# Decays of long halves made by ScalarE from the middle as a bias, the delta net's norms put ahead of the values' silu, and more unread products in the forgetting attention

### Which function is being tuned?

```python
diff = b[:, :, :, None] - b[:, :, None, :]
decay = jnp.exp(jnp.where(mask, diff, 0.0))
att = jnp.einsum('bnthk,bntshk,bnshk->bnhts', q, decay, k)
```

```python
qkv = jax.nn.silu(causal_depthwise_conv(qkv, conv_w))
q, k, v = jnp.split(qkv, [H * GDN_DK, 2 * H * GDN_DK], axis=-1)
q = l2norm(q) * GDN_DK ** -0.5
k = l2norm(k)
```

### What was edited?

In `hgrn_attention` the order of the halves becomes 0, 128, 1, 2, 64, 4, 8, 32, 16 (0 is the diagonal). For 128, 64 and 32 the decays are made by ScalarE alone, one activation for each half, head and direction, with the middle as bias (`minus` holds its negative): 16, 32 and 64 activations. For m = 1 the decay to the middle is one on the near side, so only the far side is made, and the keys are copied. GpSimd keeps m = 2, 4, 8 and 16. The diagonal's product stays in its banks, the products of halves of 64 (64x64 blocks now) are put beside it in the same banks, and one masked copy takes both. In `gdn` the norms of queries and keys run five units earlier, and the silu of the values comes after them. In `fox_attention` `fill` has four products in place of two, in four steps in place of three.

```diff
+    both[:, LEVELS - 1] += both[:, LEVELS]
...
+    levels = [0, P, 1, 2, P // 2, 4, 8, 32, 16]
+    by_bias, by_pool = (P, P // 2, 32), [2, 4, 8, 16]
+    bank_of = {0: 0, P // 2: 0, P: 1, 1: 2, 2: 3, 4: 1, 8: 2, 32: 3, 16: 1}
+    bank_free = {4: 1, 8: 2, 32: 3, 16: 5}
+    taken = [P, 1, 2, P // 2, 4, 8, 32, 16]
...
         def _(pool):
-            for j in range(2, steps):
-                if j >= 4:
-                    pool.wait_ge(s.scaled, j - 2)
-                differences(pool, j).then_inc(s.apart, 1)
+            for m in by_pool:
+                if at[m] >= 3:
+                    pool.wait_ge(s.scaled, at[m] - 2)
+                for d in range(2):
+                    near_apart(pool, m, d)
+                    last = far_apart(pool, m, d)
+                last.then_inc(s.apart, 1)
...
-                act.activation(dif[:, j % 3, :, :, :], dif[:, j % 3, :, :, :], ACT.Exp).then_inc(s.decayed, 1)
+                if m in by_bias:
+                    if n >= 3:
+                        act.wait_ge(s.scaled, n - 2)
+                    act.wait_ge(s.middles, 1)
+                    for d in range(2):
+                        for h in range(HG_HEADS):
+                            for block_at in range(0, SEQ, 2 * m):
+                                mid = block_at + (m - 1 if d == 0 else m)
+                                c = first_middle[m] + block_at // (2 * m)
+                                for side in range(2):
+                                    cols = slice(block_at + side * m, block_at + (side + 1) * m)
+                                    near = side == d
+                                    last = act.activation(dif[:, n % 3, d, h, cols], bc[:, d, h, cols], ACT.Exp, scale=-1.0 if near else 1.0,
+                                                          bias=bc[:, d, h, mid:mid + 1] if near else minus[:, d, h, c:c + 1])
+                    last.then_inc(s.decayed, 1)
...
+                else:
+                    act.wait_ge(s.apart, by_pool.index(m) + 1)
+                    act.activation(dif[:, n % 3, :, :, :], dif[:, n % 3, :, :, :], ACT.Exp).then_inc(s.decayed, 1)
...
+                    if m == 1:
+                        dve.tensor_copy(halves(ks, m, d), halves(key[:, d, :, :], m, d))
...
-            differences(dve, 1).then_inc(s.first_apart, 1)
+            for m in by_bias:
+                for d in range(2):
+                    c = first_middle[m]
+                    last = dve.tensor_scalar(minus[:, d, :, c:c + SEQ // (2 * m)].unsqueeze(3), middle(d, m), -1.0, None, ALU.mult)
+            last.then_inc(s.middles, 1)
+            for d in range(2):
+                last = far_apart(dve, 1, d)
+            last.then_inc(s.neighbours, 1)
             factors(0)
-            for j in range(1, steps):
-                factors(j)
-                take(j - 1)
-            take(steps - 1)
+            for n in range(1, NS):
+                factors(n)
+                if levels[n - 1] != 0:
+                    take(levels[n - 1])
+            take(levels[NS - 1])
...
-                if 1 <= n <= 3:
-                    fill(k, pe, 2, BANKS - 1)
+                if 1 <= n <= 4:
+                    fill(k, pe, 4, BANKS - 1)
...
-                for n in range(0, total_qk, 2):
-                    yield 31 + n // 2
+                    if j == 10:
+                        for n in (0, 2):
+                            yield 26 + n // 2
+                            normed(n)
+                for n in range(4, total_qk, 2):
+                    yield 26 + n // 2
+                    normed(n)
...
+                yield 23
+                squares(NH - 1)
+                load_tables(act)
+                for n in range(total_qk + 1):
+                    yield 24 + n // 2
+                    root(n)
+                    if n in (1, 5):
+                        last_tap(10 + n // 5)
+                for j in range(NH, 12):
+                    yield 28 + j // 2
+                    silu(j)
...
-                    yield 28 + n // 2
+                    yield 23 + n // 2
```

More of the change, by code:

```diff
@@ L826, in hgrn_attention @@
 def hgrn_attention(k, q, key, bc, att):
-    with ExitStack() as es, stage(k, "attend", "first_apart apart decayed scaled scored took") as (block, s):
+    levels = [0, P, 1, 2, P // 2, 4, 8, 32, 16]
[3 more added lines that the diff above has]
+    taken = [P, 1, 2, P // 2, 4, 8, 32, 16]
+    NS = len(levels)
+    at = {m: n for n, m in enumerate(levels)}
+    with ExitStack() as es, stage(k, "attend", "middles neighbours apart decayed scaled scored took") as (block, s):
         dif = sbuf(k, es, "dif", [P, 3, 2, HG_HEADS, SEQ])
@@ L834, in hgrn_attention @@
         qh = sbuf(k, es, "qh", [P, 2, HG_HEADS, SEQ])
-        steps = LEVELS + 2
+        minus = sbuf(k, es, "minus", [P, 2, HG_HEADS, 7])
         shape = lambda m: [P, HG_HEADS, SEQ // (2 * m), m]
[L838 to L847, removed]
+        first_middle = {P: 0, P // 2: 1, 32: 3}
@@ new lines, in middle, with far_apart, near_apart @@
+        def middle(d, m):
+            b = bc[:, d, :, :]
+            return halves(b, m, 0)[:, :, :, m - 1:m] if d == 0 else halves(b, m, 1)[:, :, :, 0:1]
+        def far_apart(eng, m, d):
+            far = 1 - d
+            return eng.tensor_tensor(halves(dif[:, at[m] % 3, d, :, :], m, far), halves(bc[:, d, :, :], m, far), middle(d, m).broadcast_to(shape(m)), ALU.subtract)
+        def near_apart(eng, m, d):
+            return eng.tensor_tensor(halves(dif[:, at[m] % 3, d, :, :], m, d), middle(d, m).broadcast_to(shape(m)), halves(bc[:, d, :, :], m, d), ALU.subtract)
@@ L856, in _ @@
         @block.scalar
         def _(act):
-            for j in range(1, steps):
-                if j == 1:
-                    act.wait_ge(s.first_apart, 1)
-                else:
-                    act.wait_ge(s.apart, j - 1)
-                act.activation(dif[:, j % 3, :, :, :], dif[:, j % 3, :, :, :], ACT.Exp).then_inc(s.decayed, 1)
+            for n, m in enumerate(levels):
+                if m == 0:
+                    continue
+                if m in by_bias:
[13 more added lines that the diff above has]
+                    last.then_inc(s.decayed, 1)
+                elif m == 1:
+                    act.wait_ge(s.neighbours, 1)
+                    for d in range(2):
+                        part = halves(dif[:, n % 3, d, :, :], m, 1 - d)
+                        last = act.activation(part, part, ACT.Exp)
+                    last.then_inc(s.decayed, 1)
+                else:
+                    act.wait_ge(s.apart, by_pool.index(m) + 1)
+                    act.activation(dif[:, n % 3, :, :, :], dif[:, n % 3, :, :, :], ACT.Exp).then_inc(s.decayed, 1)
@@ L865, in _, with factors @@
         @block.vector
         def _(dve):
[L867 to L871, removed]
+            def factors(n):
+                m = levels[n]
+                if n >= 2:
+                    dve.wait_ge(s.scored, n - 1)
+                ks, qs = kh[:, n % 2, :, :], qh[:, n % 2, :, :]
+                if m == 0:
                     dve.tensor_tensor(ks, key[:, 0, :, :], key[:, 1, :, :], ALU.add)
@@ L874, in factors @@
                     return
[L875 to L880, removed]
@@ L881, in factors @@
-                dve.tensor_tensor(halves(qs, m, 0), halves(q, m, 0), halves(back, m, 0), ALU.mult).then_inc(s.scaled, 1)
-            def take(j):
-                dve.wait_ge(s.scored, j + 1)
+                dve.wait_ge(s.decayed, n)
+                for d in range(2):
+                    if m == 1:
+                        dve.tensor_copy(halves(ks, m, d), halves(key[:, d, :, :], m, d))
+                    else:
+                        dve.tensor_tensor(halves(ks, m, d), halves(key[:, d, :, :], m, d), halves(dif[:, n % 3, d, :, :], m, d), ALU.mult)
@@ L885, in take @@
+                for d in range(2):
+                    last = dve.tensor_tensor(halves(qs, m, 1 - d), halves(q, m, 1 - d), halves(dif[:, n % 3, d, :, :], m, 1 - d), ALU.mult)
+                last.then_inc(s.scaled, 1)
+            def take(m):
+                dve.wait_ge(s.scored, at[m] + 1)
                 for i in range(2):
-                    data = k.bank[2 * (j % 2) + i][:, :].rearrange("p (h t) -> p h t", h=HG_HEADS)
+                    data = k.bank[2 * bank_of[m] + i][:, :].rearrange("p (h t) -> p h t", h=HG_HEADS)
@@ L887, in take @@
                     own = att[:, i, :, i * P:(i + 1) * P]
-                    if j == 0:
+                    if m == P:
+                        last = dve.tensor_copy(att[:, i, :, (1 - i) * P:(2 - i) * P], data)
+                    elif m == 1:
                         last = dve.tensor_copy(own, data)
-                    elif j == steps - 1:
-                        last = dve.tensor_copy(att[:, i, :, (1 - i) * P:(2 - i) * P], data)
                     else:
-                        mask = k.both[:, j - 1, :].unsqueeze(1).broadcast_to([P, HG_HEADS, P])
```

(75 more changed lines are left out.)

### What did one profiled run look like?

How to read it: one execution, slowest core, us unless ns; L and a number is a source line. 1 busy time by engine, 2 the same in 40 slices (tenths; PEclk the granted TensorE clock), 3 DMA queues, 4 the chain that set the end, 5 groups by cost and what they waited for, 6 DMA issues and landing times. The chain is left out here.

```text
span 4760.0 us, 57738 instructions
## 1 busy us (share of the span) xinstructions
PE 3996.3 (84%) x20807; PEld 2891.0 (61%) x20807; DVE 2996.5 (63%) x6030; ACT 1931.2 (41%) x4199; POOL 1042.0 (22%) x950
## 2 busy tenths in 40 slices
PE   7895787777777777796877777799989998999999
PEld 3684663233233232395732222689989997998899
DVE  7548556676666676567666665556566573564565
ACT  7632223333333333452433333454434353444553
POOL 0006214344444444204144444000010003000000
PEclk9997899999999999997999999999999998999999
DMA  9420139999999999640699999315524540254244
GB/s 376 164 86 1 54 138 421 421 420 416 417 412 418 417 414 415 276 138 23 235 421 421 421 416 414 119 62 172 159 99 144 160 160 7 72 167 150 84 151 151
DMA packets 205741, 1143.69 MB, mean 240 GB/s; under 512 B 24064, under 2 KB 25600, under 8 KB 106640
## 3 DMA queue, kind: packets, MB, share of 16 engines
q0 software_dynamic: 110592, 805.36, 40.9%
q1 hardware_dynamic: 94864, 334.65, 20.7%
HBM read 1138.87 MB, written 1.05 MB: 239 GB/s over the span
## 5 line engine op out<-in xcount | busy, mean ns | idle before, releaser
L1347 PE MATMUL bank<-rows,diag 128*128 128x512 f32 x2304 | 1087.3, 617 | 369.6 <-ACT diag L1406 369.6
L415 PE MATMUL bank<-x_high,w_high 128*128 128x272 f32 (+3 forms) x3560 | 1102.4, 310 | 22.9 <-DVE x_low L500 20.2
L415 PE MATMUL bank<-x_high,w_low 128*128 128x272 f32 (+3 forms) x3560 | 1084.1, 305 | 0.0
L415 PE MATMUL bank<-x_low,w_high 128*128 128x272 f32 (+3 forms) x3560 | 1081.7, 304 | 0.0
L1347 PEld LDWEIGHTS bank<-rows,diag 128*128 128x128 f32 x2304 | 424.8, 194 | 1025.3 <-ACT diag L1406 587.1
L1453 DVE CUSTOM_DVE_ANT_0 junk<-rows,hT 128x1024 f32<-128x1024 f32 x576 | 705.6, 1225 | 408.7 <-DMA rows<-in_peer_uv,expert 404.4
L442 ACT CAST w_high<-ring 128x1024 fp32r<-128x1024 f32 (+2 forms) x541 | 555.1, 1029 | 882.4 <-PE bank L415 869.1
L1303 POOL DMA_INDIRECT rows<-in_peer_uv,expert x576 | 615.8, 1069 | 1111.6 <-PE bank L1347 807.2
L485 DVE TENSOR_TENSOR w_low<-ring,w_high 128x1024 fp32r<-128x1024 f32 (+2 forms) x541 | 647.5, 1199 | 324.2 <-ACT w_high L442 322.7
L415 PEld LDWEIGHTS bank<-x_high,w_high 128*128 128x128 f32 (+1 forms) x3560 | 673.3, 189 | 65.3 <-DVE x_low L500 24.8
L415 PEld LDWEIGHTS bank<-x_low,w_high 128*128 128x128 f32 (+1 forms) x3560 | 674.4, 189 | 22.6
(11 more groups left out here) (396 smaller groups left out, 4812.8 us busy)
## 6 DMA issues: line engine op xcount, KB each, us to landing
ring<-in_w_gate_up SPq DMA_DIRECT2D x176, 512.0 KB, 3.5
ring<-in_w_mod SPq DMA_DIRECT2D x96, 512.0 KB, 5.4
ring<-in_w_in SPq DMA_DIRECT2D x64, 512.0 KB, 3.5
ring<-in_fox_w_in SPq DMA_DIRECT2D x64, 512.0 KB, 3.5
ring<-in_w_down SPq DMA_DIRECT2D x64, 512.0 KB, 3.4
ring<-in_peer_wq SPq DMA_DIRECT2D x32, 512.0 KB, 3.5
ring<-in_gdn_w_in SPq DMA_DIRECT2D x32, 512.0 KB, 4.0
ring<-in_w_down SPq DMA_DIRECT2D x32, 384.0 KB, 3.6
```

Source lines behind the costliest of these rows:

```text
L415: last = pe.matmul(k.bank[c % outs_banks][0:m, 0:nt], w[:, slot, cols], xx[:, t, t0:t0 + nt], start=(t == 0 and n_pass == 0), stop=(t == K ...
L1347: last = pe.matmul(k.bank[2 * (i % 2) + half][:, :], diag[:, n % 4, :], slot(n)[:, D + half * 512:D + (half + 1) * 512], start=(e == 0), s ...
```

### What were the times without the change?

| What | us |
|---|---|
| Median of three runs (lowest, highest) | 4783.97 (4783.88, 4794.37) |
| The profiled execution's own time | 4761.84 |
| Its span | 4760.0 |
| TensorE busy in the span | 3996.3 (84%) |
| VectorE busy | 2996.5 (63%) |
| ScalarE busy | 1931.2 (41%) |
| GpSimd busy | 1042.0 (22%) |
| Window 2158 to 2222, the third pass of the decayed attention: VectorE, GpSimd, ScalarE busy | 61.94, 43.42, 16.23 |
| One `fill` of two unread products in the forgetting attention (four instructions on TensorE) | 1.22 |

### What was expected?

The prediction took VectorE to bound the decayed attention before the change and ScalarE after it. Its terms summed as 4784 - 24 - 4 + 1 = 4757 us, between 4737 and 4778.

### What happened to the run time?

Faster: a run takes 0.67% less time than it did.

The changed kernel took 4745.11 us (median of 4 runs, 4737.74 to 4751.06), beside 4784.68 us of the kernel before in 4 runs: a ratio of 0.9933, 95% interval 0.9905 to 0.996. That is faster, by 19 to 45 us, and 4745.11 lies 12 us under the forecast of 4757.

A forecast was written before the change was run, and what follows sets the result against it.

The forecast's parts named there:

- The bound: Decayed attention: VectorE sets the pace, with nearly all of the third pass's 56.2 us being VectorE work.
- One reading beside it: Decayed attention: the seven steps whose differences GpSimd makes cost over 6 us each, the last two under 4.
- The size of the attention's gain: Decayed attention: a pass falls to 48 us, 8 us less, 24 us in all three passes.
- ScalarE as the pacer of a pass: Decayed attention: ScalarE becomes pacer, with 36 us work, about 4 waits, 8 from last decay to last eviction.
- ScalarE's price: Decayed attention: 112 small activations a pass, at 0.20 us fixed plus 0.8 ns a column, together 27 us.
- the way to a slower kernel: Decayed attention: small activations not overlapping at 0.35 us each add some 14 us a pass, about 4799 us; slower: 0.06.
- the eviction and VectorE's first step: Decayed attention: one eviction saved and VectorE's own first step cut to two subtractions; no separate size given.
- The delta net's term: Delta net's projection: most of the norms' 8 us tail goes, silu and TensorE stalls remain, 4 us gained.
- The unread products' term: Forgetting attention: additional unread products cost under 1 us in each of two passes, counted as 1 us more.
- its largest term: Decayed attention: 8 us less in each of three passes, 24 us in all.

### Why the prediction held, and which of its terms missed

The main cause of the gain: ScalarE took three of GpSimd's seven steps in the decayed attention, and VectorE's products, which set the pace there, are slowed by GpSimd's subtractions. With the new attention alone the kernel gained 25 us (ratio 0.9948, 0.993 to 0.9966), as much as the whole change (0.995, 0.993 to 0.997). With the rest of the new attention kept but all seven steps on GpSimd, 4 us were left (0.9991, 0.9972 to 1.0011), which can't be told from nothing, and a pass of the attention took 54.4 us in place of 48.8. And with GpSimd's subtractions left out of the kernel before, VectorE's same products of 128x512 fell from about 1.5 to 0.69 us and the kernel gained 50 us (0.9894).

The Trainium skill, page "SBUF — State Buffer", section "SBUF: two separate sides", says that a VectorE operation with two SBUF inputs and a GpSimd operation that reads SBUF hold one pair of ports in turn, each for a whole instruction. The traces agree: both engines' instructions stretch when they meet, 0.69 to 1.5 us and 1.04 to 1.5 us, and ScalarE's whole decays keep their 1.9 us.

Point by point:

- The bound was right: VectorE was busy for 54.96 of the 56.2 us of the third pass before. One reading beside it was loose: the forecast gave the long steps, over 6 us each, to the seven halves whose differences GpSimd makes, but for the last two. In the trace before, six steps took 6.2 to 6.7 us, the halves of 1 among them, whose differences VectorE makes, and the last two 3.8. A step is long when GpSimd is at work during it, on a later half.
- The size of the attention's gain was nearly right: a pass of 48 us was forecast, and the three took 49.0, 50.2 and 48.9; 24 us in three passes were forecast, and they were 20.7 us shorter in the profile of the change and 20.4 with the new attention alone.
- ScalarE as the pacer of a pass held in its sum: 36 us of work, 4 of waits and 8 from the last decay to the last eviction were forecast. In the third pass they were 34.5, 5.6 and 8.2 us. The 5.6 us are waits for GpSimd's differences, and VectorE was still busy for 42.4 us of the 49: ScalarE sets the pace in part of the pass only.
- ScalarE's price was right within 1.4 us: 27 us were estimated for the 112 small activations of a pass. They took 25.9: 4.7 us for 16 of 128 columns, 7.6 for 32 of 64, 13.6 for 64 of 32. One of 32 columns takes 0.31 us and the next starts 0.21 us later, so the way to a slower kernel, activations of 0.35 us that don't overlap, did not come about. (112 of them would take 39 us, 12 more than 27; the forecast's 14 was a slip.) The Trainium skill, page "ScalarE: Activation LUTs", section "What ACT_TABLE_LOAD costs", states about 280 ns plus 0.833 ns a column for an activation with a bias pointer, and an overlap of about 93 ns. An estimate from these figures for 32 columns is 307 ns and a start every 214 ns. The trace agrees, with 306 and 212 (medians).
- The forecast named the eviction and VectorE's first step beside GpSimd's steps without a price of their own. With all seven steps on GpSimd they took 4.7 us off VectorE's busy time in a pass, but the pass was only 1.8 us shorter, as VectorE then waited 2.88 us for the first decay; in that kernel they were worth 4 us, within noise.
- The delta net's term missed. 4 us less were forecast for norms drawn into the stream, with "a little" stalling; the kernel with this alone gained nothing (ratio 1.0009, 0.9991 to 1.0027), and the stage took 111.7 us against 111.5. The failed step is the size of the stalls: with this alone the stream became 7.7 us longer (its last eviction ends 110.1 us into the stage in place of 102.4), all that the tail lost. ScalarE's waits for the norms rose from 16.2 to 25.6 us, and VectorE's waits for ScalarE's cast of the weights from 8.4 to 18.0 us. That these waits are the cause is read from the trace; that a looser order would keep the gain was not tried.
- The unread products' term, 1 us more, is within the noise (ratio 1.0003, 0.9987 to 1.002), but the forecast gave no working for it: by the 1.22 us of two such products before, the ten added to each attention would be some 6 us of TensorE's time, an estimate. What they did to TensorE's clock was not foreseen.

So the terms were -24, -4 and +1 in the forecast, and about -25 (16 to 33 us less), 0 and 0 by the separate runs. The missed 4 us are small beside a range of 41 us, so the forecast held by its largest term. The 12 us between forecast and first median are not explained by any term: against more runs of the kernel before the change is worth 24 us.

### What carries over to other kernels?

Where VectorE sets the pace and GpSimd works beside it on SBUF, compare the length of one VectorE form in stretches with and without GpSimd. Here it doubled (0.69 to 1.5 us), and moving three of seven steps to ScalarE took a pass from 56.2 to 48.9 us although ScalarE needed 112 small activations for it (25.9 us); add up their starts first, as ScalarE was busy for 34.5 us of the pass in the end. Before work is drawn forward into a stream, look at what stands behind it in each in-order queue: here norms that waited for VectorE held up the cast of the weights behind them, and the tail's 8 us were lost again.

### What did the runs show of the hardware that was not expected?

The additional unread products got TensorE's clock back sooner, and it fell again later. In the kernel before, the first forgetting attention ran at half (1.2 of 2.4 GHz) for some 20 us and then at full clock. After, it was half for 14 us only; but some 40 us after the rise the clock went back to half for about 17 us, with TensorE busy before it fell. First the kernel before, then windows of the kernel after, TensorE's granted clock third from the end:

```profile
3143.00:3163.00 20.00, 20.00 (x84) 16.53 (x84) 7.50 (x37) 7.96 (x29) 0.00 (x0) 0.51 0.00 1
```

```profile
3133.00:3137.00 4.00, 4.00 (x18) 3.35 (x17) 1.35 (x8) 1.47 (x6) 0.00 (x0) 0.50 0.00 0
3137.00:3141.00 4.00, 4.00 (x27) 3.54 (x25) 2.02 (x11) 1.57 (x8) 0.00 (x0) 0.77 0.00 0
3141.00:3145.00 4.00, 4.00 (x34) 3.24 (x32) 1.25 (x6) 1.84 (x7) 0.00 (x0) 1.00 0.01 4
```

```profile
3175.00:3180.00 5.00, 5.00 (x37) 3.83 (x35) 3.37 (x18) 2.69 (x11) 0.00 (x0) 0.98 0.00 0
3180.00:3185.00 5.00, 5.00 (x23) 3.67 (x23) 1.59 (x8) 1.88 (x7) 0.00 (x0) 0.50 0.01 3
...
3195.00:3200.00 5.00, 5.00 (x35) 5.00 (x34) 2.36 (x3) 1.05 (x1) 0.00 (x0) 0.81 0.30 105
```

The rows show the price. The kernel after was 17.1 us ahead of the kernel before when the attention began; its first gated output came at 3145.1 against 3162.8, 17.7 us sooner; the first gate of the feed-forward at 3236.6 against 3247.3, only 10.7 us sooner. So the additional products gained under 1 us, and 7 us were lost where the clock was at half in the kernel after. The same stretch at half, 58 us into the attention, is in the profile with these products alone (first row), and it is not there with the new decayed attention alone (second row):

```profile
3200.50:3210.50 10.00, 9.20 (x44) 7.63 (x43) 2.96 (x8) 3.01 (x9) 0.00 (x0) 0.50 0.01 2
```

```profile
3186.00:3196.00 10.00, 9.20 (x74) 8.49 (x73) 6.14 (x13) 5.15 (x11) 0.00 (x0) 1.00 0.05 10
```

It was in all three profiles with the additional products and in none of four without them. A fifth without them, the one without GpSimd's differences, had other stretches at half in this attention. In the second forgetting attention the clock fell back in two profiles without the products too: with the new decayed attention alone it was granted at 0.50 from 4500.0 to 4506.5. So the products are not the only cause; why the clock fell stays open. In the timed runs of the products alone the loss can't be told from noise (ratio 1.0003, 0.9987 to 1.002).
